# A hybrid decoder layer on eight cores: 20 cache copies moved from the convolution and sample stage to the channel mix

### Which function is being tuned?

```
z  = x @ w_in                         # conv B | C | h, q k v of three head groups, gates
yc = B * causal_depthwise_conv3(C * h)
for (window, dil) in ((128,1), (512,4), (2048,16)):
    q, k = rope(q), rope(k)
    o_g, lse_g = attention over the positions at distances d, 2d, .. <= window
    new_cache_g = concat(cache_g, new k v)[-window:]      # samples: shifted by 8 rows
ya = sum_g softmax_g(lse_g) * o_g
m  = sigmoid(gc) * (yc @ w_conv_out) + sigmoid(ga) * (ya @ w_attn_out)
x1 = LN(alpha * x + m @ w_o)
x2 = LN(alpha * x1 + relu(x1 @ w_up)^2 @ w_down)          # the channel mix
```

### Which lines change?

In SP's program the four by five calls of `copy_at` in the convolution and sample stage, one at every `cC` product, are left out. In the channel mix, where a copy was tied to every fourth up product behind group 0, it is now tied to every third. The list of copies is the same, so the calls behind the removed ones take earlier entries of it, and more entries are left for the channel mix. The 16 copies of the gates and those of the output projection stay where they are.

```diff
             sp.wait_ge(S["ya"], 16)
             sp.dma_start(out=stsb[0:32, :], in_=stc).then_inc(S["d_stc"], 16)
-            for i in range(4):
-                for bi in range(NB):
-                    copy_at(B.end(("cC", i, bi)))
             sp.wait_ge(S["cst"], 8)
             sp.dma_start(out=convp_o, in_=cstp[0:2, :]).then_inc(S["d_cstp"], 16)
...
             for x in FM:
                 if x[0] == "u" and x[1] > 0:
-                    if UPN[x] % 4 == 1:
+                    if UPN[x] % 3 == 1:
                         copy_at(B.end(x) - 1)
             while left:
                 copy_at(B.end(("u", 7, 0, 0)))
```

### What did one profiled run look like?

How to read it: one execution, slowest core, us unless ns; L and a number is a source line. 1 busy time by engine, 2 the same in 40 slices (tenths; PEclk the granted TensorE clock), 3 DMA queues, 4 the chain that set the end, 5 groups by cost and what they waited for, 6 DMA issues and landing times.

```text
span 1628.2 us, 22657 instructions; the slowest of 8 cores (1619.9 to 1628.2 us)
## 1 busy us (share of the span) xinstructions
PE 1229.5 (76%) x7248; PEld 615.5 (38%) x7248; DVE 680.3 (42%) x1163; ACT 452.1 (28%) x972; POOL 220.1 (14%) x194
## 2 busy tenths in 40 slices
PE   3639688796844565647466399989899999999994
PEld 1415345353311232323233144434444444444442
DVE  0205253551342122221213044588546535535888
ACT  0103424313352011111112033356431231232442
POOL 3205041050001010101000000044200000000234
PEclk9869577595556777877778699999999999999997
DMA  9991203382328999999939744363564775221012
GB/s 182 159 184 42 58 25 91 103 181 83 103 78 131 159 161 163 175 161 160 153 71 168 154 130 129 122 188 131 104 121 95 146 142 108 62 52 27 39 79 104
DMA packets 60549, 192.27 MB, mean 118 GB/s; under 512 B 5586, under 2 KB 44882, under 8 KB 55444
## 3 DMA queue, kind: packets, MB, share of 16 engines
q0 software_dynamic: 44736, 72.09, 31.9%
q1 hardware_dynamic: 15700, 118.72, 27.2%
HBM read 247.61 MB, written 102.57 MB: 215 GB/s over the span
## 4 chain that ended last, share of the span: by engine, by line
PE 60%; DMA 17%; issue 6%; another core or an unknown queue 6%; DVE 5%; ACT 4%; POOL 1%; DVEq 0%; ACTq 0%; POOLq 0%; SPq 0%
PE ps L716 14%; PE ps L702 14%; PE ps L448 14%; DMA arena<-kc 10%; PE ps L517 4%; PE ps L546 3%; DMA arena<-wqk 3%; DMA arena<-xpt 3%; PE ps L682 3%; PE ps L652 2%; PE ps L490 2%; PE ps L598 2%; DMA v2048p<-arena 1%; DVE arena L967 1%
## 5 line engine op out<-in xcount | busy, mean ns | idle before, releaser
L448 PE MATMUL ps<-arena 128*128 128x512 bf16 (+2 forms) x1760 | 351.6, 359 | 131.8 <-DMA arena<-wcv 61.3
L448 PEld LDWEIGHTS ps<-arena 128*128 128x128 bf16 x1760 | 161.2, 103 | 309.2 <-issue 167.1
L702 PE MATMUL ps<-arena 128*128 128x512 bf16 (+1 forms) x1280 | 242.4, 348 | 1.2 <-ACT arena L896 0.9
L716 PE MATMUL ps<-arena 128*128 128x512 bf16 x1088 | 240.3, 381 | 3.8 <-DVE arena L1111 2.9
L1123 DVE TENSOR_TENSOR arena<-ps,arena 128x512 f32<-128x512 f32 x238 | 162.7, 690 | 36.4 <-DVE arena L1123 30.4
L702 PEld LDWEIGHTS ps<-arena 128*128 128x128 bf16 x1280 | 114.9, 98 | 122.8 <-issue 3.2
L716 PEld LDWEIGHTS ps<-arena 128*128 128x128 bf16 x1088 | 106.4, 98 | 131.4 <-issue 6.6
L906 ACT ACTIVATE arena<-ps 128x512 f32<-128x512 f32 (+1 forms) x160 | 82.1, 529 | 250.1 <-PE ps L702 250.0
L1111 DVE TENSOR_TENSOR arena<-arena 128x512 bf16<-128x512 f32 (+1 forms) x80 | 52.0, 650 | 152.6 <-ACT arena L906 152.6
L1056 DVE TENSOR_TENSOR arena<-ps,arena 128x512 f32<-128x512 f32 (+1 forms) x80 | 48.5, 612 | 151.6 <-ACT arena L859 121.4
L546 PE MATMUL ps<-arena 128*64 128x128 bf16 x384 | 66.9, 307 | 56.5 <-DVE arena L967 55.9
(11 more groups left out here) (114 smaller groups left out, 1260.6 us busy)
## 6 DMA issues: line engine op xcount, KB each, us to landing
kv512s<-c SPq DMA_DIRECT2D x16, 1008.0 KB, 7.1
kv2048s<-c SPq DMA_DIRECT2D x16, 1008.0 KB, 12.1
arena<-kc POOLq DMA_DIRECT2D x16, 832.0 KB, 42.6
arena<-vc POOLq DMA_DIRECT2D x16, 832.0 KB, 42.1
arena<-xm SPq DMA_DIRECT2D x17, 512.0 KB, 5.3
y<-arena SPq DMA_DIRECT2D x17, 512.0 KB, 2.7
arena<-wup POOLq DMA_DIRECT2D x8, 1024.0 KB, 13.8
arena<-wdn POOLq DMA_DIRECT2D x8, 1024.0 KB, 25.3
```

What stands on the lines that cost most here:

```text
L448: m = pe.matmul(ps[B.bank(key)][:, 0:n], w[:, kc, :], xsrc[:, kc, tok], start=(kc == 0), stop=(kc == KC - 1))
L702: m = pe.matmul(ps[B.bank(x)][:, 0:n], wup_t[G % 2][:, kc, fi * 128:(fi + 1) * 128], x1B[bi][:, kc, :], start=(kc == 0), stop=(kc == KC - 1))
L716: m = pe.matmul(ps[B.bank(key)][:, :], hid[G % 2][bi][:, fi, tt % 4 * 128:tt % 4 * 128 + 128], wdn_t[G % 2][:, fi, hf * 512:(hf + 1) * 512 ...
```

### How long did it take before?

| | us |
|---|---|
| median of 3 runs | 1630.01 (1629.77 to 1632.71) |
| the profiled execution's own time | 1629.21 |
| its span, slowest core (core 6) | 1628.2 |
| spans of the eight cores | 1619.9 to 1628.2 |
| PE busy | 1229.5 (76% of the span) |
| DVE busy | 680.3 (42%) |
| ACT busy | 452.1 (28%) |
| POOL busy | 220.1 (14%) |

### What happened to the run time?

Run time went down by 6.0%.

| | before | changed |
|---|---|---|
| median, us | 1630.64 (4 runs) | 1531.38 (4 runs, 1530.82 to 1535.53) |
| the profiled execution, us | 1629.21 | 1535.53 |
| its span, slowest core | 1628.2 (core 6) | 1534.5 (core 3) |
| spans of the eight cores | 1619.9 to 1628.2 | 1499.8 to 1534.5 |

The ratio is 0.9395 (95% interval 0.9376 to 0.9414), 99 us faster. Forecast was 1536, from a gain of 101 in the convolution and sample stage and a loss of 7 at the end. Both places show in the profile, and both terms were too small.

The account below looks back on a forecast made before the run. The prediction took the convolution and sample stage as held by DMA throughput and the channel mix by PE. From 1629.2, less 101 in the stage, plus 7 at the end, 1535.2, plus 0.8 for the median: 1536 us, range 1508 to 1572.

Parts of the forecast that it names:

- What bounded the stage: Convolution and sample stage: held by DMA throughput, engines full, PE not the limit; without the copies, gates begin near 728 us.
- The price of a copy: Stage: one copy takes 0.82 MB from the loads, 5.4 us; twenty cost 108 us, net gain 101.
- The bound of 46: Stage, least gain: a copy meeting no load takes about 2.3 us of engine time, 20 x 2.3 = 46 us.
- rival B: Stage: a copy is worth only its lone 2.3 us, gain 46, time 1591; chance 0.12 with what lies between.
- PE's own round: Stage: PE's round without waits for loads takes 48 us, so loads at 50 us still end last.
- Shorter waits can only help there: Stage: part of 32.8 us of PE's round ran at half clock after a wait; shorter waits could only help.
- The take-back of 7 us: Stage: loads (50 us) and PE (48 us) sometimes wait for each other; 7 us over four rounds, 108 becomes 101.
- More comes back (C): Stage: loads speed up to 0.179 MB/us at most, PE's 48 us round limits; gain 140, time 1497; chance 0.11.
- The end: Last part, groups 6 and 7: PE waits for wdn of group 7, 7 us lost, bounds 0 and 12.
- Four lie between, 25 us: Last part: with four copies beside it, wdn of group 7 lands after 25 us, wanted at 18.4; PE waits 6.6.
- my 20 us: Last part: by the completion-order rule wdn lands with the third copy, about 20 us, a stall of about 2.
- Groups 1 to 5 at nothing: Channel mix: wup and wdn land in 35 to 40 us, wanted after 88, so the moved copies cost 0 us.

Follow-up runs that it names:

- e1_drop20: Kernel before with the stage's 20 copies left out altogether, not moved; ratio to the kernel before 0.9276, stage 223.0 us.
- e2_mod3_only: Kernel before with the 20 copies kept in the stage, channel mix copies at every third up product; ratio to before 1.0005, stage 336.5 us.
- e3_half: Kernel before with copies kept only in rounds 0 and 1, the other 10 moved to the channel mix; ratio to before 0.9638, stage 281.6 us.
- e7_vc_half: Changed kernel with each vc load cut to 7 of its 13 blocks; ratio to the kernel before 0.9288, stage 207.3 us.
- after_again: The changed kernel itself, run once more on another chip; ratio to the kernel before 0.9380, stage 222.5 us.
- e4_none_late: Changed kernel with 38 channel mix copies spread evenly over up products of groups 1 to 5, none in groups 6 and 7; ratio to before 0.9365.
- e5_spread: Changed kernel with the 38 channel mix copies spread over up and down products, nine a group; ratio to the kernel before 0.9394.
- e9_even: Changed kernel with six copies in each of groups 1 to 5 and eight behind stores of y; ratio to the kernel before 0.9313.

### Why was the prediction right, and where it was not?

**What bounded the stage: right.** DMA throughput did, as long as the copies stood there. The gates begin at 722.1 (728 forecast), and the chain no longer goes through `kc`. `e1_drop20`, `e2_mod3_only` and `e3_half` show the cost as one of each copy. Afterwards it bounds the middle rounds only in some of the cores; in cores 0, 5 and 7 PE's chain does.

**The price of a copy: small, and its lower bound misread.** The forecast's net price is 101 / 20 = 5.05 us; 5.5, 5.7 and 5.9 were measured, net as well. The neighbouring 8 us stretches were the right rows; the whole stage's loss, 116 by the same rate, was nearer to the 111 to 114 us that the eight cores gained in the mean. The earlier trace rows held a third estimate that the prediction did not use: SP's queue filled 30.3% of 332 us, 5.0 us of the engines for each copy. The bound of 46, and the 2.3 us of rival B, rest on the earlier trace rows, where a packet's bytes stand in the slice in which it starts; the time that the packets took is in their share. A copy between 274 and 284 us, with nothing beside it, has all its bytes in 1.25 us of such a row, and filled 34.2% of the 10 us. So it held the engines for 3.4 us, and the bound should have been 68:

```profile
q1 hardware_dynamic: 32, 1.03, 34.2%
```

**PE's own round: too short.** 48 forecast, 51.6 measured in `e7_vc_half`. I had pieced it together from two rounds. Most of the missing 3.6 us lies in two rows at the head of the round, the first in the old profile's round, the second in `e7_vc_half`:

```profile
664.47 4.92 PE L448 MATMUL ps<-arena 128*128 128x512 bf16 x16 [0.42 <-DVE arena L1012]
...
551.58 6.38 PE L448 MATMUL ps<-arena 128*128 128x512 bf16 x16 [0.32 <-DVE arena L1013]
```

The granted clock in these rows was 0.73 and 0.56, and the 64 products of line 598 behind them took 6.02 and 7.60 us: together 3.0 us. "Shorter waits can only help there" did not hold: in `e7_vc_half` PE waits for no load, and before the row at 0.56 stand only its waits for DVE and ACT at the end of the round, 2.2 and 2.5 us.

The take-back of 7 us for two close chains had a ground: the queue runs dry each round, and rounds in core 3 are 54.4 instead of 52. But the net price came out above the gross 5.4, so the gross price was too small as well; how the two divide is not shown.

**More comes back (C): in part.** The queue, when full, now moves up to 1.39 MB in 8 us, 0.174 MB/us, near the 0.179 of that rival; but PE's chain of 51.6 then ends last, and the stage stopped there. By the 358 GB/s of the Trainium skill's HBM Reference, section "Specifications (TRN2)", 0.179 is my estimate of the limit; the best stretch, 0.174, agrees to 3%.

**The end: the place right, the size wrong.** "Four lie between, 25 us" is the step that failed. `wdn` of group 7 landed after 30.0 us in the slowest core, and the last part grew by 14.8 us, where I forecast 7 and set the bound at 12. Fuller engines ahead of it are not the reason: from 1372 us to the issue at 1378.9 no packet started on the core's engines. The queues at 1403 to 1409 us, and of these the part from 1404 on, show what the 25 us left out:

```profile
q1 hardware_dynamic: 43, 1.05, 73.4%
q0 software_dynamic: 21, 0.04, 3.5%
...
q1 hardware_dynamic: 16, 0.00, 0.2%
q0 software_dynamic: 8, 0.00, 0.1%
```

The load's bytes were through by 1404, 25 us after its issue, as forecast. But such a load is 128 packets of data and 16 small ones, and 8 of its small ones started only at 1407.7 to 1408.5, when the packets of the fourth copy ended (they held the engines for 0.734 x 6 = 4.4 us). The landing is at 1408.9. The rule of the Trainium skill's DMA: Bandwidth & Descriptors, section "Queues, rings and completion order", by which I estimated 20 us, is about this kind of wait, and the trace agrees with it here; my 20 us was further off than the 25, as I took the third copy for the last.

The rest is the clock: behind the wait, products of 1.89 and 3.45 us took 3.57 and 4.58, 2.8 us more, where I had allowed 0.4. And the sum was made for one core, while the slowest of eight sets the time. In cores 1, 4 and 6 the last part grew by 6.8, 6.0 and 7.0 us, as forecast, and in `after_again` by 3.3 to 12.4; that 7 fits those three and not the slowest is in part luck.

**Groups 1 to 5 at nothing: right, with less room than I said.** Landings were 23.8 and 26.4 us in the median against 88 available. But the sum of demands, which I did not make, is near the limit: in the change 34 copies and the loads took 82% of the engines, and `e4_none_late` and `e5_spread` crossed it.

The two misses, 4 to 10 us too little gained and 8 too little lost, nearly cancelled in the total. That the total came out within 5 us of 1536 is to that extent luck.

### What carries over to other kernels?

A transfer that nobody waits for still has a price where the DMA engines are full: here 5 to 6 us for each 1 MB copy, read from two neighbouring stretches with and without one. Before moving such transfers, add up the engine time of the place they go to, and look for the loads there that are wanted soon after their issue: the average was free, and the five copies beside one such load cost all that was seen to be lost. Ask which transfer will still be on the engines when the load's bytes are through. Then do the same at the other waits: four copies taken from beside one load in the gates made the gates another 22 us shorter.

### What did the runs show of the hardware?

A 1 MB copy from HBM to HBM that met no other transfer landed after 6.5 us (at 276 us of the old profile) and held the engines for 3.4 us of them; on full engines it held them for 5.0 us, and 5.5 to 5.9 us of the stage went with it.

One core of a neighbouring pair often has slower transfers than the other. In the changed kernel's profile the first nine 1008 KB copies of the channel mix (1056 to 1379 us) landed after 20.4 us in core 3 and after 10.3 us in core 2, with the same program and the same bytes; the medians, core 3 ahead:

```profile
kv2048s<-c SPq DMA_DIRECT2D x9, 1008.0 KB, 20.4
```
```profile
kv2048s<-c SPq DMA_DIRECT2D x9, 1008.0 KB, 10.3
```

Spans spread over 35 us (1499.8 to 1534.5) where they had spread over 8, and the stage over 12 (215.7 to 227.7). Why one core of a pair is favoured, and which, stays open. It doesn't take nearly full engines: in the channel mix of the kernel before, at a share of 0.50 to 0.52, these copies landed after 8.4 to 9.1 us in one core of each pair and after 11.9 to 12.7 in the other. In `e9_even`, with copies some 10 us apart, landings were 5.4 to 7.8 us in all eight cores.
